# Later adaLN weights behind the projections, a smaller DMA ring, and k/v in the order of x

## The chip, the cores and the metric

The kernel runs on all eight cores of one Trainium2 chip. Every core works on one element of the batch, and no core talks to another. A run's time is in microseconds of device time, of the slowest core. All rows of the kernel before are of core 4, the slowest core of its profiled execution.

## What is computed

One layer of a diffusion backbone, per batch element: `x` is 2048 x 1024, `ctx` is 256 x 1024.

```python
sh_a, sc_a, g_a, sh_f, sc_f, g_f = split(silu(c) @ w_ada + b_ada, 6)      # adaLN of x
csh_a, csc_a, ... = split(silu(c_ctx) @ w_ada + b_ada, 6)                 # adaLN of ctx
hc = rmsnorm(ctx, norm_mix) * (1 + csc_a) + csh_a
hx = rmsnorm(x, norm_mix) * (1 + sc_a) + sh_a
# both through w_in: q, k (convolution of width 3, silu), v, o, gates of four
# mLSTM heads; q, k, v of a grouped attention with 8 query and 2 k/v heads
hm = mlstm_bidirectional(qm, km, vm, gates, state of the context)
y_m = merge(hm, sigmoid(o))
y_a = window_attention(rope(qa), rope(ka), va, ka_c, va_c, sink)          # |i - j| <= 128, and all of ctx
x = x + g_a * (concat(y_m, y_a) @ w_out)
h = rmsnorm(x, norm_ffn) * (1 + sc_f) + sh_f
a, val = split(h @ w_up, 2)
x = x + g_f * ((gelu(dwconv(a)) * val) @ w_down)
out = rmsnorm(x, final_norm)
```

`w_ada` has six parts of 1024 columns. Parts 0 and 1 are needed by the first norm; parts 2 to 5 (the gate of the attention half, shift, scale and gate of the channel mixer) are needed later.

## The kernel before

**The program.** Python generators describe streams of work: one loads x, one normalises a row block of 128 tokens (a tile), one projects a tile, and so on. Each `yield Req(engine, needs, banks, rings, when)` says what the next step needs. A planner, `KB.run`, plays all streams against estimated durations (`dur=`, `t_act`, `t_dve`, the DMA model in `KB.dma` and `KB.dmat`) and, step by step, takes the stream that could start first. So the order of instructions on every engine is written down at build time; on the chip each engine goes through its list in order and waits on semaphores. The estimates decide only this order.

**The first 200 us.** Weights arrive by the software queue, issued by POOL, which turns float32 into bf16 on the way: parts 1 and 0 of `w_ada` as eight buffers `wada0` of [128, 2, 1024], then `wkvg` (k and v of the attention, and the gates), `wqa`, the eight `wq` (q and k of the mLSTM, 128 columns each). When all of `wq` are issued, `ada_rest` loads the other sixteen quarters of `w_ada` (256 columns each, in `adst`, two buffers) and multiplies each with the two vectors (`fm_mm`). The two `adst` lie where `qTb`, the last half of q, comes to lie, and so the convolutions of j = 2 and 3 wait for `ada`, the end of `ada_rest`. In `w_ada`, [6, 128, 8, 1024], a quarter is eight runs of 256 numbers per partition.

SP issues the plain loads in one queue (`sp_loads`): x tiles 0 to 9, the two tiles of ctx, x tiles 10 to 15, through three buffers `xbuf`; the first four wait for blocks of `wada0`. `norm_tile` squares and sums a tile on ACT, takes the power on POOL, and scales on ACT into `xnb`, which frees the xbuf. `norm_group` transposes two or four tiles on PE and ACT and DVE write `hxT` with scale and shift. From `hxT`, `kvg_tile` makes k, v and gates of a tile (rope on DVE and POOL, then a DMA transpose from `krb` into `kaT`, issued by SP), `qa_tile` the queries (the same way, from `qrb` into `ya`), and `conv_piece` the mLSTM's q and k. The k/v tiles run in two lanes, tiles 0, 2, 4, ... and 1, 3, 5, ..., where tiles 0 and 1 are those of ctx.

**Behind that.** When all k, v and queries of the attention are made, `load_wq` loads `wv` and `wo`. Then come the attention (`attn_slot`, `attn_fin`), the projections of v and o, and the forward chain of mLSTM states; `gabc`, the gate of part 2 spread over the partitions, is made when all convolutions are done, and the o projection waits for it. From about 360 to 540 us the mLSTM outputs, the output projection and the second norm run, and from 540 on the channel mixer.

[...]

Of the kernel before, what the change touches and what calls it, by code (L numbers as in the profile page):

```python
# [16 lines left out]
D = 1024  # L17
# [11 lines left out]
ARENA = 207 * 1024  # L29
# [33 lines left out]
class KB:  # L63
    def __init__(self, n_dma_slots=16):
        self.nc = bass.Bass("TRN2", target_bir_lowering=False)
# [28 lines left out]
        self.dma_free = {"sp": 0.0, "pool": 0.0, "act": 0.0}  # L94
# [86 lines left out]
    def op(self, eng, fn, reads=(), writes=(), dur=0.2, accum=False):  # L181
# [10 lines left out]
        self.etime[tok] = t0 + dur + (0.2 if eng == "pe" else 0.04)  # L192
        return tok

    def dma(self, q, out, in_, reads=(), writes=(), kbytes=256, final=False):
# [18 lines left out]
        t0 = max(self.efree[q], est + 0.06)  # L214
# [9 lines left out]
    def dmat(self, out, in_, reads=(), writes=(), dur=2.5, issue=1.15):  # L224
# [20 lines left out]
        t0 = max(self.efree[q], est + 0.06)  # L245
        self.efree[q] = t0 + issue
        s = max(t0, self.dma_free[q])
        self.dma_free[q] = s + issue * 0.5
        self.etime[tok] = s + dur
# [134 lines left out]
def t_pe(n, cnt=1):  # L384
    return cnt * max(n / 2300.0, 0.058)


def t_act(n, ptr=0, psum=True):
    return ((172 if psum else 224) + n) / 1200.0 + 0.09 * ptr + 0.02


def t_dve(n):
    return 0.155 + n / 960.0


def t_stt(n):
    return 0.215 + n / 960.0


def t_pool(n):  # L400
    return 0.1 + n * 2.1e-3
# [12 lines left out]
def build():  # L414
# [14 lines left out]
    wada_d = inp("w_ada", [6, 128, KC, 1024])  # L429
# [81 lines left out]
    R_SZ = ARENA - R_AT  # L511
# [8 lines left out]
    wada0 = [kb.sb("wada0_%d" % i, [128, 2, 1024], BF16, QK_AT + 4096 * i) for i in range(8)]  # L520
# [8 lines left out]
    xbuf = [kb.sb("xbuf%d" % i, [128, D], F32, R3 + 4096 * i) for i in range(3)]  # L529
# [13 lines left out]
    assert R4 + 3328 <= ARENA, (R4 + 3328, ARENA)  # L543
# [4 lines left out]
    adst = [kb.sb("adst%d" % i, [128, KC, 256], BF16, a) for i, a in enumerate((QK_AT + 8192, QK_AT + 12288))]  # L548
# [24 lines left out]
    def rms_ops(src, skeys, si, junk, jkey, psum=False):  # L573
        kb.op("act", lambda e: e.activation(junk, src, AF.Square, scale=1.0 / 32.0, accum_out=stat[:, 0, si:si + 1]),  # L574
              reads=skeys, writes=[jkey, ("stat0", si)], dur=1.24)

    def pow_op(src, dst, n, skey, dkey):
        kb.op("pool", lambda e: e.tensor_scalar(dst, src, EPS, None, ALU.add), reads=[skey], writes=[dkey], dur=0.23)  # L578
        kb.op("pool", lambda e: e.tensor_tensor(dst, dst, nhalf[:, 0:n], ALU.pow), reads=[dkey, "nhalf"], writes=[dkey], dur=0.47 + 0.15 * n)
# [57 lines left out]
    def norm_bank(sis, xof_, dst, t0, hkeys, sc_i, sh_i, pat, xd, c0_, per, n):  # L637
# [15 lines left out]
        for eng in ("act", "dve"):  # L653
# [3 lines left out]
            for c in range(c0_, c0_ + per):  # L657
# [20 lines left out]
    def fm_mm(q, j0, nj, piece, pkeys):  # L678
# [8 lines left out]
        kb.op("pe", mm, reads=pkeys + ["sc2"], writes=[PS(b)], dur=0.03 * nj * KC)  # L687
# [36 lines left out]
    def rope(src, nh, t, dst, skey, dkey, t1, t2, k1, k2):  # L724
# [7 lines left out]
        for f in range(2):  # L732
# [145 lines left out]
    def conv_piece(j, g):  # L878
# [9 lines left out]
        yield Req("pe", hs, banks=1, when=lambda: j in wq_of and "qkcw" in kb.made and (j >= 4 or len(kmm) == 4 * NG + 4) and (j not in (2, 3) or "ada" in kb.made), rings=[R_acc], rank=0.0)  # L888
# [1012 lines left out]
```

How the kernel before makes its waits and increments, by code:

```python
            def emit(e, lst):  # L348
                for (waits, fn, inc) in lst:
                    for (k, v) in waits:
                        e.wait_ge(sems[k], v)
                    if fn is None:
                        continue
                    ins = fn(e)
                    ins.then_inc(sems[inc[0]], inc[1])
```

## Time and profile before

| | us |
|---|---|
| three runs: median (lowest to highest) | 996.1 (992.17 to 1111.3) |
| the profiled execution: span of the slowest core | 984.0 |
| spans of the eight cores | 976.5 to 984.0 |
| lies around the span, against the median | 12.1 |
| PE busy in the span | 828.8 (84%) |
| DVE, ACT, POOL busy | 607.8, 467.1, 373.1 |

The times are of whole executions, the profile is of one execution and one core. Busy times say how much work there is, not what sets the end; for that the rows below go by stages of the span and by what ended each wait.

### The profile page before, as it was taken

How to read it: one execution, taken by the hardware profiler on the slowest of the kernel's cores; microseconds unless marked ns; L12 is line 12 of the kernel's file. 1: busy time of each engine (PE TensorE's matmuls, PEld its weight loads, DVE VectorE, ACT ScalarE, POOL GpSimd, SP SyncE). 2: the span in 40 equal slices, each digit the busy share in tenths (PEclk: the TensorE clock that was granted, in tenths of full speed). 3: DMA queues.
4: the chain of work that ended last, by engine and by line, in shares of the span. 5: the costliest groups of instructions: out<-in, count | busy, mean ns of one | idle time of the engine just before them, and what ended most of it. 6: DMA issues, size and time to landing. Idle time of an engine off the chain costs nothing.

```text
span 984.0 us, 18564 instructions; the slowest of 8 cores (976.5 to 984.0 us)
## 1 busy us (share of the span) xinstructions
PE 828.8 (84%) x5658; PEld 453.4 (46%) x5658; DVE 607.8 (62%) x1191; ACT 467.1 (47%) x810; POOL 373.1 (38%) x454
## 2 busy tenths in 40 slices
PE   0163798889988785778789999999999999999995
PEld 0132465545444343344445555545555555555552
DVE  0041587877755657678767666556555665666777
ACT  0265744476765764668666442213422133222553
POOL 2143577647633537676632531003210033001244
PEclk9996899988999995889999999999999999999998
DMA  9989989750000317223224841113320133000124
GB/s 144 215 205 203 162 92 123 87 99 13 7 12 12 60 32 131 77 61 79 56 80 98 153 80 32 22 22 57 49 47 1 25 57 70 1 1 11 65 87 192
DMA packets 65166, 74.29 MB, mean 75 GB/s; under 512 B 32176, under 2 KB 48560, under 8 KB 64688
## 3 DMA queue, kind: packets, MB, share of 16 engines
q0 software_dynamic: 27008, 37.79, 25.8%
q1 hardware_dynamic: 38064, 35.32, 14.4%
q8 instruction: 50, 0.82, 0.3%
q14 instruction: 44, 0.36, 0.1%
HBM read 95.60 MB, written 8.39 MB: 106 GB/s over the span
## 4 chain that ended last, share of the span: by engine, by line
PE 66%; DMA 11%; issue 6%; ACT 6%; DVE 5%; POOL 3%; SPq 0%; ACTq 0%; DVEq 0%; POOLq 0%
PE pp L720 44%; PE pp L1744 16%; DMA xbuf<-x 4%; DMA wada<-w_ada 3%; PE pp L1270 2%; ACT pT L1246 2%; PE pp L1241 1%; DMA ymT<-ytm 1%; DMA xbuf<-ctx 1%; PE pp L645 1%; PE pp L1147 1%; POOL vwb L1134 1%; DMA kaT<-krb 1%; DMA gainh<-gain 1%; DMA adst<-w_ada 1%
## 5 line engine op out<-in xcount | busy, mean ns | idle before, releaser
L720 PE MATMUL pp<-hxT,wub 128*128 128x410 bf16 (+3 forms) x1760 | 325.7, 337 | 0.5 <-ACT ytm L1497 0.5
L720 PEld LDWEIGHTS pp<-hxT,wub 128*128 128x128 bf16 x1760 | 171.7, 98 | 143.8 <-issue 2.8
L1685 ACT ACTIVATE fac<-pp,ffcw 128x410 f32<-128x410 f32 (+1 forms) x110 | 75.9, 691 | 156.9 <-PE pp L720 156.7
L1750 DVE TENSOR_TENSOR x<-pp,x 128x512 f32<-128x512 f32 x128 | 87.2, 686 | 67.8 <-PE pp L1744 67.7
L1705 ACT ACTIVATE fac<-fac 128x410 f32<-128x410 f32 (+1 forms) x110 | 59.8, 543 | 117.3 <-DVE fac L1700 117.0
L1744 PE MATMUL pp<-wdb,qT 128*128 128x512 bf16 x384 | 103.7, 379 | 0.3 <-DVE kT L1707 0.2
L1696 DVE SCALAR_TENSOR_TENSOR fac<-pp,ffcw,fac 128x410 f32<-128x410 f32 (+2 forms) x110 | 70.3, 639 | 37.4 <-ACT fac L1685 36.7
L1744 PE MATMUL pp<-wdb,kT 128*128 128x512 bf16 x320 | 89.9, 379 | 0.4 <-PE pp L720 0.4
L210 POOL DMA_DIRECT2D wub<-w_up x22 | 12.3, 563 | 200.2 <-PE pp L720 200.2
L1246 ACT ACTIVATE pT<-pp 128x1024 bf16<-128x1024 f32 x78 | 77.0, 1031 | 15.2 <-PE pp L1241 15.0
L1700 DVE SCALAR_TENSOR_TENSOR fac<-pp,ffcw,fac 128x410 f32<-128x410 f32 (+1 forms) x110 | 70.9, 644 | 12.2 <-DVE fac L1696 0.9
L720 PE MATMUL pp<-hxT,wq 128*128 128x414 bf16 (+2 forms) x320 | 65.1, 353 | 0.8 <-DVE rt L734 0.5
L1744 PEld LDWEIGHTS pp<-wdb,qT 128*128 128x128 bf16 x384 | 37.4, 98 | 42.3 <-issue 1.1
L1644 POOL TENSOR_TENSOR wdb<-wdb,gfbc 128x1024 bf16<-128x1024 bf16 x22 | 47.0, 2156 | 24.8 <-DMA wdb<-w_down 24.7
L667 DVE TENSOR_SCALAR hxT<-pp,scsh 128x256 bf16<-128x256 bf16 (+1 forms) x73 | 27.7, 431 | 45.7 <-ACT hxT L664 45.5
L578 POOL TENSOR_SCALAR stat<-stat 128x1 f32<-128x1 f32 x50 | 13.8, 277 | 109.8 <-ACT xnb L574 51.6
L1160 POOL TENSOR_TENSOR Cst<-Cst,gd 128x516 f32<-128x516 f32 x34 | 38.2, 1123 | 27.1 <-DVE Cst L1154 24.7
L645 PE MATMUL pp<-identb,xnb 128*128 128x128 bf16 x144 | 14.7, 275 | 39.4 <-ACT xnb L618 30.3
L1707 DVE TENSOR_TENSOR qT<-fac,pp 128x410 bf16<-128x410 f32 (+1 forms) x60 | 34.6, 578 | 21.1 <-PE pp L720 12.6
L1744 PEld LDWEIGHTS pp<-wdb,kT 128*128 128x128 bf16 x320 | 31.1, 98 | 33.7 <-issue 1.2
L1134 POOL TENSOR_TENSOR vwc<-v,gd 128x516 bf16<-128x516 bf16 x32 | 33.8, 1061 | 32.2 <-ACT pT L1246 20.8
L574 ACT ACTIVATE xnb<-xbuf 128x1024 bf16<-128x1024 f32 x18 | 18.9, 1051 | 56.6 <-DMA xbuf<-x 50.9
(172 smaller groups left out, 1433.0 us busy)
## 6 DMA issues: line engine op xcount, KB each, us to landing
wub<-w_up POOLq DMA_DIRECT2D x22, 512.0 KB, 6.2
xbuf<-x SPq DMA_DIRECT2D x16, 512.0 KB, 8.6
adst<-w_ada POOLq DMA_DIRECT2D x16, 512.0 KB, 8.5
x<-x SPq DMA_DIRECT2D x16, 512.0 KB, 3.8
out<-x SPq DMA_DIRECT2D x16, 512.0 KB, 2.7
wdb<-w_down POOLq DMA_DIRECT2D x22, 256.0 KB, 7.0
wada<-w_ada POOLq DMA_DIRECT2D x8, 512.0 KB, 17.8
wq<-w_qk POOLq DMA_DIRECT2D x8, 256.0 KB, 12.4
```

The costliest lines, as they stand in the source:

```text
L720: ins = e.matmul(ps1(b)[:, c0:c0 + n], lhs(k), rhs(k), start=(k == 0), stop=(k == KC - 1))
L1134: kb.op("pool", lambda e: e.tensor_tensor(bufof[vk][:], V1(ti)[:], gd[:, 1, ti, d_, :].unsqueeze(2).to_broadcast([128, 4, 129]), ALU.mult) ...
L1160: kb.op(eng, lambda e: e.tensor_tensor(cs, cs, gd[:, 2, ti, d_, :].unsqueeze(2).to_broadcast([128, 4, 129]), ALU.mult), reads=[("Cst", d_) ...
L1246: kb.op("act", lambda e: e.activation(bufof[pk][:].rearrange("p a c -> p (a c)"), ps2(b), AF.Exp, scale=0.125), reads=[PS(b), PS(b + 1)], ...
L1644: kb.op("pool", lambda e: e.tensor_tensor(wd[:], wd[:], gfbc[:], ALU.mult), reads=[w] + GF, writes=[w], dur=2.2)
L1685: kb.op("act", lambda e: e.activation(ac[:, 0:m], ps1(ba)[:, o0 - i0:o1 - i0], AF.Identity, bias=ffcw[:, c, 3:4], scale=ffcw[:, c, 1:2]), ...
L1696: kb.op("dve", lambda e: e.scalar_tensor_tensor(ac[:, s:m], ps1(ba)[:, o0 - i0 - 1 + s:o1 - i0 - 1], ffcw[:, c, 0:1], ac[:, s:m], ALU.mult ...
L1700: kb.op("dve", lambda e: e.scalar_tensor_tensor(ac[:, 0:m - s2], ps1(ba)[:, o0 - i0 + 1:o1 - i0 + 1 - s2], ffcw[:, c, 2:3], ac[:, 0:m - s2 ...
L1705: kb.op("act", lambda e: e.activation(ac[:, 0:m], ac[:, 0:m], AF.Gelu_apprx_tanh), reads=[ak], writes=[ak], dur=t_act(m, 0, False))
L1707: kb.op("dve", lambda e: e.tensor_tensor(gt[:, o0:o1], ac[:, 0:m], ps1(bv)[:, 0:m], ALU.mult), reads=[ak, PS(bv)], writes=[GK(gk, g)], dur ...
L1744: ins = e.matmul(ps1(b), bufof[gk[i]][:, T * 128:(T + 1) * 128], bufof[ws[i]][:, half * 512:(half + 1) * 512], start=(i == 0), stop=(c == ...
L1750: kb.op("dve", lambda e: e.tensor_tensor(xs, ps1(b), xs, ALU.add), reads=[PS(b), ("x1_%d" % T, half)], writes=[("x1_%d" % T, half)], dur=t ...
```

## The change

- The software queue's descriptor memory is 4096 bytes per partition, and the arena grows from 211968 to 225088 bytes. The top 12288 bytes (`EX_AT`) hold the two `adst` and a fourth `xbuf`.
- `w_ada` lies in HBM as 24 blocks of 256 columns, [24, 128, 8, 256]. A block is one run of 2048 numbers per partition. Parts 1 and 0 are loaded as four blocks each, and `ada_first` multiplies each block by itself.
- `ada_rest` waits until `wo`'s load is issued, where it waited for all of `wq`. The convolutions of j = 2 and 3 no longer wait for `ada`.
- The two lanes of k/v tiles go through x tiles 0 to 9, the two of ctx, then x tiles 10 to 15.
- The planner's estimates are other numbers throughout, some 60 of them; the DMA model becomes one of two queues that share a rate (`flow`).

```diff
-ARENA = 207 * 1024
+SCRATCH = 4096
+ARENA = 225088
...
-        self.nc = bass.Bass("TRN2", target_bir_lowering=False)
+        self.nc = bass.Bass("TRN2", target_bir_lowering=False, dynamic_dma_scratch_size=SCRATCH)
...
-        t0 = max(self.efree[eng], est + 0.06)
+        t0 = max(self.efree[eng], est + 0.16)
...
+    def flow(self, q, t, cost):
+
+        s = max(t, self.dma_free[q])
+        o = "pool" if q == "sp" else "sp"
+        share = 0.4 if q == "sp" else 0.6
+        other = self.dma_free[o]
+        end = s + cost
+        if other > s:
+            end = s + cost / share
+            served = cost
+            if end > other:
+                served = (other - s) * share
+                end = other + cost - served
+            self.dma_free[o] = other + served
+        self.dma_free[q] = end
+        return end
...
-        self.efree[q] = t0 + (0.95 if q == "pool" else 0.45)
-        s = max(self.efree[q], self.dma_free[q])
-        rate = 300.0 if s > 50.0 else 210.0 if q == "pool" else 110.0
-        self.dma_free[q] = s + kbytes / rate
-        self.etime[tok] = self.dma_free[q] + 2.0
+        self.efree[q] = t0 + (0.75 if q == "pool" else 0.45)
+        self.etime[tok] = self.flow(q, self.efree[q], kbytes / 322.0) + 2.0
...
-    return ((172 if psum else 224) + n) / 1200.0 + 0.09 * ptr + 0.02
+    return (80 + n) / 1200.0 + 0.085 * ptr
...
-    return 0.155 + n / 960.0
+    return 0.067 + n / 960.0
...
-    wada_d = inp("w_ada", [6, 128, KC, 1024])
+    wada_d = inp("w_ada", [24, 128, KC, 256])
...
-    R_SZ = ARENA - R_AT
+    EX_AT = ARENA - 12288
...
-    wada0 = [kb.sb("wada0_%d" % i, [128, 2, 1024], BF16, QK_AT + 4096 * i) for i in range(8)]
+    wada0 = [kb.sb("wada0_%d" % i, [128, KC, 256], BF16, QK_AT + 4096 * i) for i in range(8)]
...
-    xbuf = [kb.sb("xbuf%d" % i, [128, D], F32, R3 + 4096 * i) for i in range(3)]
+    NXB = 4
+    xbuf = [kb.sb("xbuf%d" % i, [128, D], F32, R3 + 4096 * i if i < 3 else EX_AT + 8192) for i in range(NXB)]
...
-    adst = [kb.sb("adst%d" % i, [128, KC, 256], BF16, a) for i, a in enumerate((QK_AT + 8192, QK_AT + 12288))]
+    adst = [kb.sb("adst%d" % i, [128, KC, 256], BF16, a) for i, a in enumerate((EX_AT, EX_AT + 4096))]
...
-    for i in range(4):
-        kb.dma("pool", wada0[4 + i][:], wada_d[1][:, 2 * i:2 * i + 2, :], writes=["wada0_%d" % (4 + i)], kbytes=1024)
-    for i in range(4):
-        kb.dma("pool", wada0[i][:], wada_d[0][:, 2 * i:2 * i + 2, :], writes=["wada0_%d" % i], kbytes=1024)
+    for i in (4, 5, 6, 7, 0, 1, 2, 3):
+        kb.dma("pool", wada0[i][:], wada_d[i], writes=["wada0_%d" % i], kbytes=1024)
...
         for q in (1, 0):
-            ks = ["wada0_%d" % (4 * q + i) for i in range(4)]
-            yield Req("pe", ks + ["sc2", "badafm"], banks=1)
-            yield from fm_mm(q, 0, 8, lambda k, j, q=q: wada0[4 * q + k // 2][:, k % 2, j * 128:(j + 1) * 128], ks)
+            for i in range(4):
+                ks = ["wada0_%d" % (4 * q + i)]
+                yield Req("pe", ks + ["sc2", "badafm"], banks=1)
+                yield from fm_mm(q, 2 * i, 2, lambda k, j, w=wada0[4 * q + i]: w[:, k, j * 128:(j + 1) * 128], ks)
...
+    KORD = [NCT + t for t in range(10)] + [0, 1] + [NCT + t for t in range(10, NT)]
     for i in range(2):
-        sig.append((0.0, lane(range(i, NTT, 2), kvg_tile, i)))
+        sig.append((0.0, lane(KORD[i::2], kvg_tile, i)))
...
-        yield Req("pe", hs, banks=1, when=lambda: j in wq_of and "qkcw" in kb.made and (j >= 4 or len(kmm) == 4 * NG + 4) and (j not in (2, 3) or "ada" in kb.made), rings=[R_acc], rank=0.0)
+        yield Req("pe", hs, banks=1, when=lambda: j in wq_of and "qkcw" in kb.made and (j >= 4 or len(kmm) == 4 * NG + 4), rings=[R_acc], rank=0.0)
...
-        kb.dma("pool", buf[:], wada_d[q][:, :, qu * 256:(qu + 1) * 256], writes=[a], kbytes=1024)
+        kb.dma("pool", buf[:], wada_d[4 * q + qu], writes=[a], kbytes=1024)
...
-        yield Req("pool", when=lambda: all(j in wq_of for j in JORD))
+        yield Req("pool", when=lambda: "wo" in kb.last_w)
...
-        "w_ada": _blocks(f(w_ada)[0], 1024),
+        "w_ada": _blocks(f(w_ada)[0], 256),
```

## Rows read from the trace of the kernel before

**Rows 1.** Stages of core 4: length, then busy time and count of each engine.

```profile
core 4: us, PE busy (x) PEld busy (x) DVE busy (x) ACT busy (x) POOL busy (x), PEclk, DMA share, GB/s
...
40.00:73.00 33.00, 15.79 (x80) 8.25 (x80) 11.36 (x27) 18.71 (x29) 11.59 (x23) 0.99 0.90 204
73.00:116.00 43.00, 20.39 (x184) 13.57 (x184) 14.08 (x37) 25.74 (x37) 17.91 (x28) 0.74 1.14 196
116.00:200.00 84.00, 74.24 (x646) 46.98 (x646) 64.73 (x174) 42.35 (x86) 58.47 (x79) 0.97 0.91 97
200.00:360.00 160.00, 141.94 (x1278) 73.21 (x1277) 105.25 (x178) 109.06 (x151) 74.07 (x73) 0.95 0.18 33
360.00:540.00 180.00, 139.13 (x1025) 81.13 (x1024) 130.61 (x325) 118.80 (x260) 108.56 (x140) 0.88 0.37 81
540.00:960.00 420.00, 419.53 (x2253) 219.83 (x2252) 261.38 (x423) 137.32 (x226) 81.98 (x78) 1.00 0.24 47
```

**Rows 2.** Chain that ended last, 0 to 130 us: start, length, what.

```profile
72.87 12.55 DMA xbuf<-ctx
...
90.10 7.24 DMA xbuf<-x
```

**Rows 3.** Waits of SP's queue, 60 to 120 us: total, times, longest.

```profile
SPq L351 <- ACT xnb L618: 30.5, 11, 7.8
```

**Rows 4.** Tile adst: duration min/median/max in ns, first and last start.

```profile
L210 POOL DMA_DIRECT2D adst<-w_ada x16: 882/939/976, 72.9 to 185.4; - x16
...
  DMA adst<-w_ada: 3.8, 4
...
DMA to landing us min/median/max: 6.1/8.5/23.3
```

**Rows 5.** Tile xbuf: the same columns.

```profile
L574 ACT ACTIVATE xnb<-xbuf x18: 1039/1056/1057, 29.6 to 112.6; 128x1024 bf16<-128x1024 f32 x18
...
L618 ACT ACTIVATE xnb<-xbuf,stat x18: 1132/1138/1149, 32.0 to 115.0; 128x1024 bf16<-128x1024 f32 x18
L210 SPq DMA_DIRECT2D xbuf<-x x16: 327/328/338, 20.2 to 103.2; - x16
...
DMA to landing us min/median/max: 3.9/8.8/19.9
```

**Rows 6.** The page's DMA issues: KB each, median us to landing.

```profile
wub<-w_up POOLq DMA_DIRECT2D x22, 512.0 KB, 6.2
...
x<-x SPq DMA_DIRECT2D x16, 512.0 KB, 3.8
```

**Rows 7.** Tile wkvg: the k/v projection of the x tiles.

```profile
L720 PE MATMUL pp<-wkvg,hxT x128: 276/279/289, 125.6 to 190.1; 128*128 128x272 bf16 x128
```

**Rows 8.** Timeline of PE, 135 to 138 us.

```profile
135.41 2.02 PE L720 MATMUL pp<-wkvg,hxT 128*128 128x272 bf16 x16
137.26 0.54 PE L685 MATMUL pp<-sc,adst 128*128 128x2 bf16 x16
137.67 1.91 PE L720 MATMUL pp<-hxTc,wq 128*128 128x256 bf16 x16
```

**Rows 9.** Timeline of PE, 38 to 56 us.

```profile
54.28 1.87 PE L645 MATMUL pp<-identb,xnb 128*128 128x128 bf16 x16 [14.40 <-ACT xnb L618]
```

**Rows 10.** Timeline of ACT, 46 to 50 us.

```profile
46.73 1.06 ACT L574 ACTIVATE xnb<-xbuf 128x1024 bf16<-128x1024 f32 x1 [8.86 <-DMA xbuf<-x]
...
47.78 1.46 ACT L664 ACTIVATE hxT<-pp,scsh 128x256 bf16<-128x256 bf16 x3
```

**Rows 11.** Tile krb: its transposes on SP.

```profile
L241 SPq DMA_TRANSPOSE kaT<-krb x18: 1093/1127/2457, 119.1 to 198.4; - x18
```

**Rows 12.** Tile gabc: who makes it.

```profile
L994 ACT COPY gabc<-pp x2: 587/598/610, 260.2 to 265.4; 128x512 f32<-128x512 f32 x2
```

**Rows 13.** Waits of SP's queue, whole span.

```profile
SPq L351 <- POOL krb L737: 19.1, 6, 7.4
```

**Rows 14.** The page's DMA queues: packets, MB, share.

```profile
q0 software_dynamic: 27008, 37.79, 25.8%
```

More of the change, by code:

```diff
@@ L222, in dma, with dmat @@
         return tok
-    def dmat(self, out, in_, reads=(), writes=(), dur=2.5, issue=1.15):
+    def dmat(self, out, in_, reads=(), writes=(), dur=1.8, issue=1.2):
         reads = list(reads)
@@ L244, in dmat @@
         self._commit(tok, reads, writes)
-        t0 = max(self.efree[q], est + 0.06)
+        t0 = max(self.efree[q], est + 0.16)
         self.efree[q] = t0 + issue
-        s = max(t0, self.dma_free[q])
-        self.dma_free[q] = s + issue * 0.5
-        self.etime[tok] = s + dur
+        self.etime[tok] = self.flow(q, t0, dur) + 1.2
         return tok
@@ L384, in t_pe @@
 def t_pe(n, cnt=1):
[L385 removed]
+    return cnt * max(n / 2400.0 + 0.0025, 0.056)
 def t_act(n, ptr=0, psum=True):
[L389 removed]
+    return (80 + n) / 1200.0 + 0.085 * ptr
 def t_dve(n):
[L393 removed]
+    return 0.067 + n / 960.0
 def t_stt(n):
[L397 removed]
+    return 0.127 + n / 960.0
 def t_pool(n):
[L401 removed]
+    return 0.02 + n * 2.4e-3
 GW = 410
@@ L574, in rms_ops @@
         kb.op("act", lambda e: e.activation(junk, src, AF.Square, scale=1.0 / 32.0, accum_out=stat[:, 0, si:si + 1]),
-              reads=skeys, writes=[jkey, ("stat0", si)], dur=1.24)
+              reads=skeys, writes=[jkey, ("stat0", si)], dur=1.04)
     def pow_op(src, dst, n, skey, dkey):
-        kb.op("pool", lambda e: e.tensor_scalar(dst, src, EPS, None, ALU.add), reads=[skey], writes=[dkey], dur=0.23)
-        kb.op("pool", lambda e: e.tensor_tensor(dst, dst, nhalf[:, 0:n], ALU.pow), reads=[dkey, "nhalf"], writes=[dkey], dur=0.47 + 0.15 * n)
+        kb.op("pool", lambda e: e.tensor_scalar(dst, src, EPS, None, ALU.add), reads=[skey], writes=[dkey], dur=0.25)
+        kb.op("pool", lambda e: e.tensor_tensor(dst, dst, nhalf[:, 0:n], ALU.pow), reads=[dkey, "nhalf"], writes=[dkey], dur=0.35 + 0.16 * n)
     def rstd_op(si):
         pow_op(stat[:, 0, si:si + 1], stat[:, 1, si:si + 1], 1, ("stat0", si), ("stat1", si))
-    R_xbuf = Ring([("xbuf%d" % i) for i in range(3)])
+    R_xbuf = Ring([("xbuf%d" % i) for i in range(NXB)])
     R_xnb = Ring([("xnb%d" % i) for i in range(NXN)])
-    xof = {("xbuf%d" % i): xbuf[i] for i in range(3)}
+    xof = {("xbuf%d" % i): xbuf[i] for i in range(NXB)}
     xnof = {("xnb%d" % i): xnb[i] for i in range(NXN)}
@@ L695, in ada_first @@
         for q in (1, 0):
-            ks = ["wada0_%d" % (4 * q + i) for i in range(4)]
-            yield Req("pe", ks + ["sc2", "badafm"], banks=1)
-            yield from fm_mm(q, 0, 8, lambda k, j, q=q: wada0[4 * q + k // 2][:, k % 2, j * 128:(j + 1) * 128], ks)
+            for i in range(4):
+                ks = ["wada0_%d" % (4 * q + i)]
+                yield Req("pe", ks + ["sc2", "badafm"], banks=1)
+                yield from fm_mm(q, 2 * i, 2, lambda k, j, w=wada0[4 * q + i]: w[:, k, j * 128:(j + 1) * 128], ks)
         kb.made.add("adaf")
-        M0, M1 = [("modfm", 0, 0)], [("modfm", 1, 0)]
+        M0, M1 = [("modfm", 0, j) for j in (0, 2, 4, 6)], [("modfm", 1, j) for j in (0, 2, 4, 6)]
         yield Req("dve", M0 + M1)
@@ L748, in kvg_tile @@
         if ti < NCT:
-            kb.op("dve", lambda e: e.tensor_copy(krb[i2][:], ps1(b)[:, 0:128]), reads=[PS(b)], writes=["krb%d" % i2], dur=0.25)
+            kb.op("dve", lambda e: e.tensor_copy(krb[i2][:], ps1(b)[:, 0:128]), reads=[PS(b)], writes=["krb%d" % i2], dur=0.2)
         else:
@@ L753, in kvg_tile @@
         kb.op("act", lambda e: e.copy(va1[:, ti, :, 0:64], ps1(b)[:, 128:256].rearrange("p (h d) -> p h d", h=2)),
-              reads=[PS(b)], writes=[("va1", ti)], dur=0.27)
+              reads=[PS(b)], writes=[("va1", ti)], dur=0.16)
         kb.give(b)
         yield Req("sp", ["krb%d" % i2])
-        kb.dmat(kaT[:, ti * 128:(ti + 1) * 128].unsqueeze(1), krb[i2][:], reads=["krb%d" % i2], writes=[("kaT", ti)], dur=2.2, issue=0.4)
+        kb.dmat(kaT[:, ti * 128:(ti + 1) * 128].unsqueeze(1), krb[i2][:], reads=["krb%d" % i2], writes=[("kaT", ti)], dur=0.7, issue=1.1)
         kb.made.add(("kv", ti))
@@ L924, in conv_piece @@
             yield Req("pool", [tk])
-            kb.op("pool", lambda e: e.tensor_tensor(th[:, 0:m], th[:, 0:m], ac[:, 0:m], ALU.mult), reads=[tk, ak], writes=[tk], dur=0.2 + m * 2.1e-3)
-            kb.op("pool", lambda e: e.tensor_tensor(dst, th[:, 0:m], ac[:, 0:m], ALU.add), reads=[tk, ak], writes=[dk], dur=0.2 + m * 2.1e-3)
+            kb.op("pool", lambda e: e.tensor_tensor(th[:, 0:m], th[:, 0:m], ac[:, 0:m], ALU.mult), reads=[tk, ak], writes=[tk], dur=t_pool(m))
+            kb.op("pool", lambda e: e.tensor_tensor(dst, th[:, 0:m], ac[:, 0:m], ALU.add), reads=[tk, ak], writes=[dk], dur=t_pool(m))
         else:
@@ L1134, in make_vw @@
         kb.op("pool", lambda e: e.tensor_tensor(bufof[vk][:], V1(ti)[:], gd[:, 1, ti, d_, :].unsqueeze(2).to_broadcast([128, 4, 129]), ALU.mult),
-              reads=[V1K(ti), (V1K(ti), "ones"), ("gd", 1)], writes=[vk], dur=1.05)
+              reads=[V1K(ti), (V1K(ti), "ones"), ("gd", 1)], writes=[vk], dur=1.0)
     def pairv(b, w):
@@ L1310, in scale_wout @@
             kb.op(eng, lambda e, k=k: e.tensor_tensor(wout[k][:], wout[k][:], gabc[:], ALU.mult),
-                  reads=["wout%d" % k, ("gabc", 0), ("gabc", 1)], writes=["wout%d" % k], dur=2.2 if eng == "pool" else 1.3)
+                  reads=["wout%d" % k, ("gabc", 0), ("gabc", 1)], writes=["wout%d" % k], dur=2.3 if eng == "pool" else 1.2)
             kb.made.add("wout%d" % k)
```

60 lines of the change are left out of this document (30 added, 30 removed).

## The prediction

> **What bounds the kernel now.** I read the stages first, then the chain, then the tiles on it. By stages [rows 1], PE leaves 17.2 us idle in 40 to 73, 22.6 in 73 to 116, 9.8 in 116 to 200, 18.1 in 200 to 360, 40.9 in 360 to 540 and only 0.5 in the 420 us of the channel mixer. So the last stage is matmul time and can't shrink; what a change can win lies ahead of 540, and this change works ahead of 200. From 73 to 116 the DMA share is 1.14, the highest of the table, while PE is busy for 20.4 of 43 us at a granted clock of 0.74. There the chain runs through loads of ctx and x, which take 12.55 and 7.24 us each [rows 2], and SP, which issues them, waits in 11 places and 30.5 us for ACT to free an xbuf [rows 3]. The reader is to see a ring of three buffers whose loads come back slowly. What slows them is in the same stretch: the later adaLN loads start at 72.9 [rows 4], when eight of the 18 row blocks have yet to be loaded, and nothing needs their weights for a long time. A load of an xbuf lands after 8.8 us in the median and 19.9 at most [rows 5]; the same 512 KB of x, loaded again later into x1, land after 3.8 [rows 6]. From 116 on PE is busy for 88% and works off what piled up, first of all the k/v projections of all sixteen x tiles, none of which runs before 125.6 [rows 7], because each lane of `kvg_tile` begins with a context tile and those are loaded after ten x tiles.
>
> **The base.** The profiled execution spans 984.0 us; the median of the runs is 996.1, so 12.1 us lie around the span. I work in the span and add 12.1 at the end.
>
> **The x stream: 15 us earlier.** Now the last eight loads are issued from 72.9 [rows 2] to 103.2 [rows 5], one per 4.3 us, and the last normalisation ends at 115.0 + 1.1 = 116.1. With the sixteen loads moved behind `wo`, and a fourth xbuf, ACT sets the pace: 1.06 + 1.14 us for the norm [rows 5], and about 0.73 for its share of the transposed copies, which [rows 10] has as 1.46 for two tiles; say 3.0 per tile. Eight tiles behind a first landing at 72.9 + 3.8 end at 100.7, which is 15.4 earlier; I take 15. Lower bound: landings stay at 8.8 and the fourth buffer alone stretches the ring, 4.3 x 3/4 = 3.2 per tile, so 72.9 + 8.8 + 25.8 = 107.5 and a gain of 8.6. Upper bound: the norm alone, 2.2 per tile, end at 94.3, a gain of 22. I take the middle because ACT's copies can't leave this stretch. Work that follows the last x tile moves with it, as long as the backlog of PE behind it is the same; the next term is about that backlog.
>
> **k/v in the order of x: 7 us.** Two k/v tiles take PE 137.26 - 135.41 = 1.85 us [rows 8]. Ten x tiles come ahead of the context ones, so up to 9.3 us leave the dense stretch behind 116 and fall into idle time. I take 7, as the last few tiles will meet a busy PE anyway; bounds 0 and 9.3.
>
> **First tiles and 256-column blocks: 3 us.** PE stands for 14.4 us until 54.28 [rows 9], because ACT waits 8.86 us for the third x load with the copies of the first two tiles queued behind it [rows 10]. With blocks of 256 columns the adaLN products are done a few microseconds earlier, and the planner's new DMA model, which makes these early loads later, can put those copies first. What PE could then do early is k/v and query work of two tiles, so 3 us; bounds 0 and the 8.9 of ACT's wait.
>
> **Clock: 3 us.** In 73 to 116, 20.4 us of PE work ran at 0.74 [rows 1]. [...]
>
> **Less traffic beside the transposes: 3 us.** Of the 9.8 us of PE idle in 116 to 200, 3.8 are waits for the adaLN weights themselves [rows 1, 4]; the rest mixes with rope tiles that wait for their DMA transposes. Bounds 0 and 9.8.
>
> **What the moved work costs: 2.5 us.** Sixteen products of 137.67 - 137.26 = 0.41 us [rows 8] make 6.6 us. The loads are spread evenly over 72.9 to 185.4 [rows 4], so 38% of this lies ahead of 116 in idle time today and will lie in dense time: 2.5 us. Bounds: 0, and 6.6 plus the same 3.8 of waits. POOL issues each in 0.94 us now [rows 4], 15 us in all; they move from the stretch ahead of 185 to the one behind `wo`, where POOL is busy for 74 of 160 us [rows 1], so 0 there too. The loads' consumers have room: k/v ends near 170 instead of 198 [rows 11], the four quarters that `gabc` needs are two rounds of two buffers, 19 us at 8.5 + 1 each (a w_up load of the same size lands after 6.2 [rows 6]), and `gabc` is made at 260.2 now [rows 12], 232 when shifted, because it waits for all convolutions. All sixteen take 76 us, until 246; their last user, the second norm, comes far behind. The condition that held j = 2 and 3 back until `ada` falls away, too: PE gets more to choose from, cost 0.
>
> **Measured durations: 0, with wide bounds.** They reorder everything ahead of 540. If the mLSTM stage (22.7% idle) became as dense as the attention stage (11.3%), 20.5 us would be won; if attention became as loose as mLSTM, 18.3 lost [rows 1]. Behind 540 PE has no gap to move.
>
> **Sum.** 15 + 7 + 3 + 3 + 3 - 2.5 = 28.5, a span of 955.5 and a time of 967.6, so **968**.
>
> **The rivals.** *The stream stays slow.* x keeps 8.6, k/v meets a busy PE, no other gain arrives and the moved loads cost 2.5 + 3.8: 2.3 us in all, 994. For it speaks that the weights of q and k still load in this stretch; against it, that landing without company is less than half [rows 5, 6].
> *Given back.* The start wins its 28.5, and the new order loses 18.3 in the attention stage: 986. For it speaks that PE there is busy for 142 of 160 us beside ACT with 109 [rows 1]; against it, that this is still mostly PE's work, which starts earlier.
> *SP's queue fills up (slower than before).* Ten k transposes now stand between the x loads in SP's order. Each takes 1.13 us to issue [rows 11] and holds SP until POOL has made `krb`: 3.2 us in the mean of six such waits, 7.4 at most [rows 13]. The x loads behind it stand as long. At the mean, ten cost 43 and the time is 1011; at the longest, 85 and 1053; the middle is 1032. It decides from 2.9 us per transpose on, where the 28.5 are used up. Against it: the fourth xbuf gives SP one tile of lead, and SP waits for ACT rather than POOL in this stretch today [rows 3].
> [...]
> [...]
>
> **How the numbers follow.** About 2%, 20 us, is what a measurement of this kernel tells from no change. The forecast has 0.72, nearly all of it below 976; the slow stream 0.12, given back 0.10, SP's queue 0.04, the ring 0.02. Faster by over 2%: 0.70. Within 2%: 0.25 (both middle cases, the forecast's upper end, the low end of SP's queue). Slower: 0.05. The range reaches from 943 (the forecast with the 20.5 of a denser mLSTM stage and some of the x stream's upper bound) to 990, which takes in what is given back and leaves out the slow stream and the two slower cases.
>
> **What would show it.** [...] The last x load is issued near 90 and normalised near 101; the DMA share of that stretch falls under 1. k/v products start near 50 and end near 170. The adaLN products come in 170 to 250 without waits on DMA. The stages behind (160, 180, 420 us long) keep their lengths within 10. The prediction is wrong if x loads still land after 8 us, if SP waits for POOL's `krb` between them, or if the attention or mLSTM stage changes its length by more than the start wins.

## The result, and the profile after

The changed kernel takes 982.3 us (median of 4 runs, 979.62 to 986.02) against 995.6 for the kernel before in the same comparison: a ratio of 0.987, with a 95% interval of 0.984 to 0.990. It is 13 us faster, less than half of the forecast 28.5, and inside the 2% that was to count as no change. The profiled execution spans 981.8 us, 970 to 976 on the seven other cores, and took 983.3 as a whole. So 1.5 us lie around the span, as in the timed runs of the kernel before (995.54 with a slowest core of 994.0): the 12.1 of the base is not time around the span. The profiled execution of the kernel before, 984.0, was a quicker one than the median run. The medians of the eight spans, 981.5 and 972.2, differ by 9.

The stages of the slowest core, as in [rows 1] (length; busy time and count of each engine; granted clock; DMA share):

```profile
core 5: us, PE busy (x) PEld busy (x) DVE busy (x) ACT busy (x) POOL busy (x), PEclk, DMA share, GB/s
40.00:73.00 33.00, 22.11 (x111) 12.09 (x110) 11.14 (x30) 17.20 (x28) 11.66 (x21) 0.84 1.05 208
73.00:116.00 43.00, 31.22 (x227) 19.77 (x225) 28.70 (x75) 32.95 (x55) 26.07 (x39) 0.92 0.72 162
116.00:200.00 84.00, 75.14 (x499) 42.35 (x500) 66.96 (x148) 54.02 (x97) 44.48 (x63) 0.94 0.33 57
200.00:360.00 160.00, 134.75 (x1387) 72.32 (x1385) 105.15 (x172) 97.47 (x134) 84.42 (x84) 0.93 0.51 72
360.00:540.00 180.00, 139.78 (x1014) 80.79 (x1015) 123.34 (x319) 115.73 (x251) 98.53 (x131) 0.88 0.33 77
540.00:960.00 420.00, 419.00 (x2247) 219.28 (x2246) 262.80 (x424) 136.54 (x225) 81.75 (x78) 1.00 0.24 47
```

From 40 to 116 PE does 17 us more than before, and the DMA share of the second line is 0.72 instead of 1.14. That is the start as forecast. But from 200 to 360 PE works 134.8 us where it worked 141.9, and from 360 to 540 it is as loosely filled as before: what was done early left holes later, not an earlier end.

The same tiles as in [rows 4, 5, 7], of the changed kernel (duration min/median/max in ns, first and last start), with the products of the attention's last step:

```profile
L630 ACT ACTIVATE xnb<-xbuf,stat x18: 1135/1148/1153, 33.4 to 118.8; 128x1024 bf16<-128x1024 f32 x18
L228 SPq DMA_DIRECT2D xbuf<-x x16: 327/332/1210, 20.7 to 109.3; - x16
...
DMA to landing us min/median/max: 3.9/9.5/22.3
...
L733 PE MATMUL pp<-wkvg,hxT x128: 277/279/434, 44.3 to 171.7; 128*128 128x272 bf16 x128
...
L697 PE MATMUL pp<-sc,adst x256: 163/163/177, 201.8 to 326.3; 128*128 128x2 bf16 x128
L228 POOL DMA_DIRECT2D adst<-w_ada x16: 527/591/600, 179.8 to 313.8; - x16
...
L1284 PE MATMUL pp<-va,pT x624: 190/193/247, 178.9 to 368.2; 128*128 128x65 bf16 x156
```

And of the kernel before (core 4) the one line that [rows 1 to 14] lack:

```profile
L1270 PE MATMUL pp<-va,pT x624: 190/193/262, 200.7 to 365.9; 128*128 128x65 bf16 x156
```

On these two cores the attention starts 22 us earlier and ends 2 later (3 earlier by the medians below). k/v runs from 44 to 172, as forecast, but the x stream ends no earlier than before, and the adaLN products, forecast to be done by 246, run until 326. The software queue moved its 37.79 MB in fewer than half of the 27008 packets of [rows 14]:

```profile
q0 software_dynamic: 12672, 37.79, 24.4%
```

For all kernels of this study, medians over the eight cores of what such tile lines give, in us. "v/o asked" is the issue of `wv`; "o last" the last output-gate projection; "att. end" the last product with the exps; "mLSTM" the first masked score tile `sTm`; "out" the products with `wout`; "w_up last" the last product with w_up. Times are medians of all runs; ratios are to the kernel before, timed beside each (995.6, 995.5 for e1 to e4, 992.7 for f, 993.2 for g), and leave runs with a slowed die out.

| kernel | time | ratio, 95% | last norm | v/o asked | o last | att. end | mLSTM | out first | out last | w_up last |
|---|---|---|---|---|---|---|---|---|---|---|
| before | 995.6 | 1 | 117.3 | 203.9 | 361.1 | 367.1 | 363.1 | 389.8 | 524.4 | 954.0 |
| changed | 982.3 | .987 (.984–.990) | 118.2 | 177.1 | 338.0 | 364.1 | 340.9 | 378.2 | 518.2 | 947.5 |
| e1 | 964.6 | .970 (.964–.976) | 116.5 | 175.4 | 330.9 | 351.8 | 336.8 | 368.6 | 510.4 | 934.1 |
| e2 | 965.9 | .972 (.964–.979) | 122.9 | 191.7 | 336.6 | 353.8 | 342.1 | 370.5 | 507.5 | 930.6 |
| e3 | 986.7 | .988 (.978–.999) | 109.0 | 164.7 | 338.2 | 347.1 | 343.1 | 368.8 | 514.8 | 945.5 |
| e4 | 980.1 | .985 (.978–.992) | 119.8 | 186.2 | 336.8 | 365.5 | 340.9 | 382.8 | 518.0 | 949.0 |
| f0 | 969.1 | .977 (.974–.980) | 105.8 | 203.4 | 346.2 | 369.8 | 348.9 | 374.9 | 507.9 | 939.5 |
| f1 | 989.2 | .995 (.991–.998) | 105.8 | 203.3 | 363.9 | 357.9 | 365.9 | 395.8 | 531.5 | 954.7 |
| f2 | 994.3 | 1.000 (.995–1.004) | 106.8 | 207.2 | 371.6 | 365.6 | 373.6 | 402.8 | 532.5 | 964.0 |
| f3 | 981.1 | .989 (.987–.992) | 106.5 | 196.7 | 358.3 | 352.3 | 360.3 | 389.5 | 519.6 | 950.8 |
| g1 | 969.6 | .978 (.975–.982) | 112.2 | 202.8 | 328.6 | 356.6 | 332.9 | 378.4 | 513.8 | 937.5 |
| g2 | 976.6 | .985 (.982–.989) | 106.0 | 203.8 | 337.0 | 374.6 | 343.0 | 379.2 | 517.8 | 941.3 |
| g3 | 972.1 | .982 (.978–.985) | 115.1 | 207.9 | 335.5 | 359.9 | 340.7 | 382.8 | 519.6 | 943.1 |
| g4 | 963.5 | .971 (.968–.975) | 117.2 | 206.1 | 325.9 | 360.3 | 329.8 | 371.1 | 506.0 | 930.0 |

Read across the second line: 26.8 us are won when `wv` is asked for, 23 are left at the last output-gate projection, 3 at the end of the attention, 6 at the last output tile and at the last product with w_up. So the place to look is the attention.

### The profile page after: what moved, and what is told of

It is laid out like the page before. It is cut to its first block, busy times and chain, and to the rows that moved or that the text cites. A ratio compares the mean times of both kernels' runs of the same rounds, so it can differ in the third digit from the quotient of the medians.

```text
span 981.8 us, 18576 instructions; the slowest of 8 cores (969.6 to 981.8 us)
## 1 busy us (share of the span) xinstructions
PE 838.2 (85%) x5658; PEld 455.9 (46%) x5658; DVE 617.0 (63%) x1197; ACT 468.6 (48%) x810; POOL 367.4 (37%) x454
## 3 DMA queue, kind: packets, MB, share of 16 engines
q0 software_dynamic: 12672, 37.79, 24.4%
## 4 chain that ended last, share of the span: by engine, by line
PE 66%; DMA 11%; DVE 6%; issue 6%; ACT 5%; POOL 5%; SPq 1%; DVEq 0%; POOLq 0%; ACTq 0%
PE pp L733 43%; PE pp L1758 15%; DMA xbuf<-x 4%; DMA wada<-w_ada 3%; DMA ymT<-ytm 3%; PE pp L1284 2%; PE pp L1255 2%; ACT pT L1260 1%; DMA wv<-w_v 1%; PE pp L657 1%; PE pp L1161 1%; DVE pT L1265 1%; POOL vwb L1148 1%; DVE hsum L1491 1%; PE pp L1136 1%
## 5 line engine op out<-in xcount | busy, mean ns | idle before, releaser
L733 PE MATMUL pp<-hxT,wub 128*128 128x410 bf16 (+3 forms) x1760 | 325.9, 337 | 0.1
L1719 ACT ACTIVATE fac<-fac 128x410 f32<-128x410 f32 (+1 forms) x110 | 59.9, 544 | 117.3 <-DVE fac L1714 117.2
L228 POOL DMA_DIRECT2D wub<-w_up x22 | 12.3, 562 | 205.6 <-PE pp L733 205.5
L1710 DVE SCALAR_TENSOR_TENSOR fac<-pp,ffcw,fac 128x410 f32<-128x410 f32 (+2 forms) x110 | 70.3, 639 | 28.6 <-ACT fac L1699 26.8
L733 PE MATMUL pp<-hxT,wq 128*128 128x414 bf16 (+2 forms) x320 | 62.3, 344 | 5.0 <-DVE hxT L679 4.3
L733 PE MATMUL pp<-wout,ymT 128*128 128x512 bf16 x128 | 37.9, 424 | 10.5 <-DMA ymT<-ytm 7.3
L733 PEld LDWEIGHTS pp<-hxT,wq 128*128 128x128 bf16 x320 | 30.6, 99 | 29.7 <-issue 8.9
L1265 DVE TENSOR_TENSOR pT<-pT,mneg 128x1024 bf16<-128x1024 bf16 x30 | 33.6, 1127 | 16.0 <-ACT pT L1260 16.0
```

Source lines behind the costliest of these rows:

```text
L733: ins = e.matmul(ps1(b)[:, c0:c0 + n], lhs(k), rhs(k), start=(k == 0), stop=(k == KC - 1))
L1265: kb.op("dve", lambda e: e.tensor_tensor(bufof[pk][:].rearrange("p a (g t) -> p (a g) t", g=4), bufof[pk][:].rearrange("p a (g t) -> p (a ...
L1710: kb.op("dve", lambda e: e.scalar_tensor_tensor(ac[:, s:m], ps1(ba)[:, o0 - i0 - 1 + s:o1 - i0 - 1], ffcw[:, c, 0:1], ac[:, s:m], ALU.mult ...
L1719: kb.op("act", lambda e: e.activation(ac[:, 0:m], ac[:, 0:m], AF.Gelu_apprx_tanh), reads=[ak], writes=[ak], dur=t_act(m, 0, False))
```

## The experiments

Why would the attention not end earlier? Its exps lie in a ring of buffers `pT`, five for each tile and freed only by that tile's last products. Two more join in a stream that the change left as it was:

```
    def more_pT():
        yield Req("pool", when=lambda: "ada" in kb.made and len(cdone) == NPIECE)
        R_pT.give("pT5")
        R_pT.give("pT6")
```

These two lie where the convolutions had their tanh buffers, so they need `cdone`. "ada", the end of the late adaLN products, cost nothing before: it came at 197.5 and the last convolution's tanh at 259.6. Now the tanh is done at 228, and "ada" comes at 324.

**e1: the ring without "ada".**

```
-        yield Req("pool", when=lambda: "ada" in kb.made and len(cdone) == NPIECE)
+        yield Req("pool", when=lambda: len(cdone) == NPIECE)
```

> The changed kernel, but the two spare exp buffers (pT5, pT6) join the ring when the last convolution is done, no longer also when the last adaLN product is done. Theory 'ring': the attention of the changed kernel ends as late as before (364 against 367, though the projections start 27 earlier) because these two buffers come at 326 instead of near 235; with them early its tiles come every 10 to 11 us instead of 12 from 240 on, the last product with the exps ends near 350 to 355, and the kernel takes 968 to 974. Rival 'order': the tiles are paced by what is placed between them on TensorE and ScalarE, so the attention still ends within 3 of 364 and the time is 979 to 985.

964.6, 18 us below the changed kernel, and the attention ends at 351.8: the theory of the ring, a little better than it said. The attention's last products in 240 to 330 and 330 to 372, first of the changed kernel (core 5), then of e1 (core 2); 40 products are a tile, 32 the first and the last:

```profile
240.00:330.00 90.00, 9.66 (x280) 9.13 (x280) 0.98 0.61 82
330.00:372.00 42.00, 8.82 (x152) 8.32 (x152) 0.80 0.31 51
```

```profile
240.00:330.00 90.00, 11.02 (x320) 10.32 (x320) 1.00 0.55 85
330.00:372.00 42.00, 6.23 (x112) 5.90 (x112) 0.74 0.53 92
```

Eight tiles instead of seven in the first stretch, and three instead of four left over. PE's list shows the ring, too: in the changed kernel each of the tiles 2 to 12 (counted from 0) begins behind the last product of the tile before it, as five buffers force; in e1 tiles 5, 7, 9 and 11 to 15 begin ahead of it. The late adaLN products end even later in e1 (334), so it isn't their place that held the attention but the condition tied to them. Behind the attention e1 gains more: the stages of core 2,

```profile
360.00:540.00 180.00, 149.72 (x1035) 84.91 (x1035) 126.99 (x317) 119.49 (x261) 100.71 (x133) 0.92 0.37 85
540.00:960.00 420.00, 409.51 (x2183) 212.82 (x2181) 265.66 (x419) 134.94 (x223) 83.52 (x85) 0.99 0.23 51
```

have PE busy for 10 us more in 360 to 540, partly with w_up products that the changed kernel does behind 540, where 9.5 us of PE's work are gone. Of the 1760 w_up products 292 begin before 540 in e1 and 219 in the changed kernel (medians of the cores).

**e2: the late loads asked for early again.**

```
-        yield Req("pool", when=lambda: "wo" in kb.last_w)
+        yield Req("pool", when=lambda: all(j in wq_of for j in JORD))
```

> The changed kernel, but the late adaLN blocks are asked for as before, as soon as the eight q/k blocks are, so that only the new memory, the block form, the k/v order and the durations are left of the change. Theory 'late products hold the attention': adaLN products end near 190 again, the spare exp buffers come with the last convolution near 245, the attention ends near 352 to 358; against that the start gives back 8 to 15 of its 27, as 4 MB run beside x again and the wait for these blocks comes back; 976 to 986. Rival 'the place of these loads makes the whole start gain': the start is back at its old times, v/o weights asked for near 200 and the time 990 to 997. Rival 'the place is worth nothing': within 3 of 982 with the start unmoved (v/o weights asked for near 177).

965.9, better than every forecast in it. v/o are asked for at 191.7, 14.6 later than in the changed kernel, the x stream ends 5 later, and yet the attention ends at 353.8 and the time is that of e1. So what the later place of the loads brings at the start, 15 us, is worth nothing at the end, and its side effect on the ring cost 16.

**e3: the old durations.** All `dur=`, the functions `t_*` and the model of the queues (`flow`) as before; the rest changed.

> The changed kernel, but planned with the old durations and the old model of the DMA queues; memory, loads, blocks and k/v order stay changed. My forecast put this part at 0, with 20 either way. Theory 'ring' and theory 'late products': the measured durations do nothing, 977 to 988 and the attention still ends near 364. Rival 'order': the new order is what holds the attention back, so that with the old one the attention ends 10 or more earlier and the time is 965 to 974. Third reading: the new durations are themselves part of the gain, and without them the time is 988 to 1000.

986.7 with a wide interval that takes in the changed kernel's: the durations are worth nothing that can be told. The milestones did move: x ends at 109, v/o are asked for at 164.7 and the attention ends at 347, 17 earlier, as 'order' would have it. The first output tile comes as early as in e1 (368.8), but the last one gains only 3 of it and the last w_up product 2, and 222 w_up products begin before 540, hardly more than in the changed kernel. So an early end of the attention does not shorten the kernel by itself.

**e4: k/v in the old order.**

```
-        sig.append((0.0, lane(KORD[i::2], kvg_tile, i)))
+        sig.append((0.0, lane(range(i, NTT, 2), kvg_tile, i)))
```

> The changed kernel, but k/v in the old order (both context tiles first). Theory: the start gain of 27 comes from the k/v products that now fill TensorE from 44 on instead of 128; without the new order the v/o weights are asked for near 195 to 204 instead of 177. What the end loses is less, since the start gain is mostly given back before the end of the attention: 983 to 990. Rival 'the start gain is from the lighter traffic': v/o weights still asked for near 180, time 980 to 984.

The request for v/o comes 9.1 later (186.2, between the two theories), close to the upper bound that the prediction had for this part, 9.3, and the time is 980.1: no loss.

**f0: TensorE in place of the transposing DMAs.** The 66 `dmat` become `transposes` into a PSUM bank and a copy by DVE (`krb`, `ymT`) or ACT (`ya`).

> The changed kernel with its 66 transposing DMAs done on TensorE (the products of four 128x128 transposes took 0.38 in the changed kernel) and a copy out of PSUM on VectorE or ScalarE. A ground for the next three, and a test by itself: 48 x 0.38 + 18 x 0.1 is 20 us more on TensorE, some 13 of it in stretches that TensorE fills; against that the wait from a tile's last value to its transposed form, 3.9 (9.5 beside w_up loads), falls to near 1 for the tiles behind the attention. If the cost wins: 988 to 1000. If the first transposes of the mLSTM tiles beside w_up were a price: 972 to 982.

969.1, 13 us below the changed kernel (11 by the ratios), though its v/o weights are asked for as late as before (203) and its attention ends latest of all so far (369.8). The first output tile comes 5 us behind that, where the changed kernel takes 14. In the changed kernel (core 5) the chain that ended last reads (start, length, what):

```profile
369.54 0.70 DVE yat L1298
370.41 2.77 SPq L256
373.33 9.47 DMA ymT<-ytm
382.80 0.45 issue
383.25 3.59 PE pp L733 x8
```

The first transposing DMA of an mLSTM tile takes 9.47 us (8.57 to 10.29 on the eight cores). Three w_up loads had been asked for at 369.25; the median of the sixteen is 2.7:

```profile
DMA to landing us min/median/max: 2.4/2.7/9.5
```

In f0 (core 5) the same step is four products on PE and a copy, from 375.1 to 377.0:

```profile
L605 PE MATMUL pp<-identb,ytm x64: 216/218/314, 375.1 to 503.4; 128*128 128x128 bf16 x64
...
L761 DVE COPY ymT<-pp x16: 410/416/425, 376.6 to 503.7; 128x512 bf16<-128x512 bf16 x16
```

So four blocks take 1.9 us here by PE and a copy, against 2.4 at the least by the transposing DMA. f0 changes every order too, so how much of its gain this step is stays open.

**f1: f0 with e1's edit.**

> f0 with the two spare exp buffers given at the last convolution (the edit of e1). Theory 'ring': the same lever moves this kernel, whose order is another: attention ends 8 to 14 earlier than in f0 and the time is 8 to 18 less. Rival 'order' (e1's gain came of a luckier order): within 4 of f0.

Half of it came. The attention ends 11.9 us earlier, as in e1 (12.3), so the ring is what holds it in both. But the time is 20 us above f0, 18 points of a thousand by the ratios. The output-gate projections of core 2, first f0, then f1:

```profile
L733 PE MATMUL pp<-wo,hxT x128: 376/379/634, 281.4 to 348.0; 128*128 128x512 bf16 x128
```

```profile
L733 PE MATMUL pp<-wo,hxT x128: 376/379/634, 314.8 to 363.5; 128*128 128x512 bf16 x128
...
L1019 ACT COPY gabc<-pp x2: 585/585/585, 313.4 to 315.1; 128x512 f32<-128x512 f32 x2
```

They begin right behind `gabc`, which needs the first four late adaLN quarters. Two of these are loaded at once, and the next load has to wait until PE comes to a product that frees a buffer (waits of POOL in f1, 200 to 400 us: total, times, longest):

```profile
POOL adst L228 <- PE pp L697: 42.0, 4, 17.7
```

PE had the products late in its list, among the attention and projections that the freed ring lets come first, and POOL stood for 42 us. mLSTM tiles start when the last output-gate projection is done: 363.9, then 365.9. The last blocks of `wout` are loaded behind the same projection, and the first output tile (395.8) follows the last of them to be scaled (done at 394.7, medians).

The late projections hold the attention, too. `attn_slot` asks for `T <= PACE * work[0] / WORK + 1`: tile T may begin when its share of the convolutions and projections is placed. Counted from PE's lists, this held tiles 13 to 15 in f1, f2 and f3, and from tile 2 on none in the other kernels of the table. In f1 (core 2) tile 13 begins at 320.84, behind the third output-gate projection, 15 us after the last products of tile 12 began:

```profile
305.75 2.36 PE L1295 MATMUL pp<-va,pT 128*128 128x65 bf16 x40 [1.75 <-ACT pT L1271]
...
314.82 3.96 PE L733 MATMUL pp<-wo,hxT 128*128 128x512 bf16 x16
...
319.02 1.89 PE L733 MATMUL pp<-wo,hxT 128*128 128x512 bf16 x8
320.84 0.82 PE L1266 MATMUL pp<-ya,kaT 64*128 64x512 bf16 x6
```

**g2: f1 with those projections freed.**

```
-    diag = kb.sb("diag", [128, D], F32, R1)
+    diag = kb.sb("diag", [128, D], F32, EX_AT + 8192)
-        yield Req("pe", hk_ + ["wo"], ..., when=lambda: v_free(t + NCT) and "gabc" in kb.made and "gain" in kb.made)
+        yield Req("pe", hk_ + ["wo"], ..., when=lambda: v_free(t + NCT) and "gain" in kb.made)
```

> f1 with the diagonal from which the gate row is spread moved out of the projections' buffers into the memory of the fourth x buffer, so that the output-gate projections no longer wait until the gate row is made of the late adaLN products. In f1 the first of them came at 316 (238 in the changed kernel) and the last at 364. Theory: they come from near 285 on and end near 345, the attention ends 355 to 365, and f1's 989 falls to 962 to 975. Rival: what held f1 is the waiting of TensorE and GpSimd for the late blocks themselves (42 and 47 in f1), which stays: 982 to 992.

976.6, just above the theory's range; the ratio falls from 0.995 to 0.985. The projections run from 222 and end 27 earlier, so `gabc` had held them. (The 42 and 47 in the expectation are one wait, POOL's, counted at both ends.) The attention, though, ends at 374.6, 17 later than in f1 and outside what was expected; that PE and ACT now have the projections to do in between is my reading, not shown.

**g1: f0 with the late loads early (the edit of e2).**

> f0 with the late adaLN blocks asked for early, as in e2, so that their products, the spare exp buffers and the gate of the output-gate projections no longer come after 300. Theory 'two ends': the mLSTM tiles start 3 to 5 behind the last output-gate projection and the first output tile needs the end of the attention as well; f0 has 346 and 370, f1 364 and 358. With both free: attention ends 348 to 356, projections 333 to 340, the time 950 to 962. Rival 'place of the loads': late loads spare the start, so early ones cost it 8 or more, and the time is 968 to 978.

969.6, the same as f0. That lies in the rival's range, but not for its reason: the start loses nothing (v/o asked for at 202.8 against 203.4). So neither theory holds. Both ends are free (projections 328.6, attention 356.6, some 13 to 18 earlier than in f0), but the first output tile comes 45 behind the first mLSTM tile instead of 26. Two ends do not suffice as an account.

**f2 and f3: two variations of f1.** f2 has the edit of e4. f3:

```
-    pT_at = [... five at R3 ...] + [R4 + 3328, R4 + 3328 + 2048]
+    pT_at = [... five at R3 ...] + [R4 + 3328, R4 + 3328 + 2048] + [EX_AT + 8192 + 2048 * i for i in range(2)]
+    def more_pT2():
+        yield Req("pool", when=lambda: xs_done())
+        for i in range(2):
+            R_pT.give("pT%d" % (7 + i))
```

> f1 with k/v in the old order. With the late buffers (e4) the order of k/v moved the request for the v/o weights by 9 and the time by nothing. Theory 'given back': it is worth something as soon as the attention can follow: 5 to 10 more than f1. Rival: the attention is paced from behind, and what the start gains is worth nothing here either; within 3 of f1.

> f1 with two exp buffers more, in the memory of the fourth x buffer once the last x tile is normalised: 7 from the first attention tile on, 9 from the last convolution on. If the ring still holds the attention after e1's edit, its end moves again by 5 to 12 and the time by 3 to 8. Rival 'order': with seven buffers the pace is set by what lies between the tiles on TensorE and ScalarE; within 3 of f1.

f2 is 5 points of a thousand above f1, the lower end of 'given back': attention and projections both end 8 us later. f3 is 5 below f1, and the attention ends 5.6 earlier, but so do the projections, and in both kernels tile 13 begins at 320.8. As the last three tiles follow the projections in f1 to f3, neither run tells what the start or the ring is worth by itself.

**g3 and g4: two variations of g1.** g3 has k/v in the old order, g4 `NXB = 3`.

> g1 with k/v in the old order: if nothing is given back behind it any more, the 7 of my forecast for this order should show, 4 to 10 above g1; if the tiles are paced from behind, within 3 of g1.

> g1 with three x buffers, as before. My forecast gave the x stream 15 with the fourth buffer as a part of it. If it is worth something: the last x tile is normalised 4 to 10 later than in g1 and the time is 3 to 8 above. If ScalarE's own pace sets it: within 2 of g1 in both.

g3 is 2.6 us above g1, in a place where less is given back: the rival, by a little. g4's x stream ends 5 later than g1's, as the first reading had it, and the time is 6 *lower*, as neither had it.

## Why the prediction was wrong

**The step that failed** is "the loads' consumers have room ... all sixteen take 76 us, until 246; their last user, the second norm, comes far behind". They took 124 us, and their last user was not the second norm: `more_pT` waited for them and held two of the attention's seven buffers back from about 230 to 324. At the end of the attention that had given back all but 3 of the 26.8 us, and no output tile begins before this end. e1 shows it: the one condition is worth 18 us, and without it the kernel takes 964.6, where 968 was forecast; e2, where the loads come early enough for it, agrees with 16. Freeing the buffers is shown as the cause of the attention's end (e1, e2, f1); that the rest of e1's 18 (projections 7 earlier, 73 more w_up products ahead of 540) follows from it, and is not a luckier order, is argued only, and e3, where the attention ends at 347.1 and the time stays, speaks against so simple a path. f1 shows that the same lever can end in a loss. The kernel before with five buffers to the end was not measured.

**The 76 us** were mis-sized. I had rounds of two buffers, 9.5 each. Landings were shorter than the 8.5 assumed (a median of 6.7), but each buffer is handed back by a product that stands in PE's list among attention and projections, and the next load stands in POOL's list among its products, one round per 16 us (124 by eight). The cost of the products was too low as well: PE is busy with each for 0.53, with all for 8.5, now all in the dense stage, where I took 2.5 from 0.41 each, the distance of two starts in [rows 8].

**The rival "given back"** (986, chance 0.10) is what happened, by its time and its stage. Its mechanism, a looser order from the new durations, is not: with the old ones (e3) the time is the same.

**The x stream** was my largest term, 15 us, and it was 0: the last tile is normalised at 118 as before. Loads of an xbuf issued from 72 on are eased (6.0 us to land in the median, 8.6 before), but the ten ahead of them take 15.2 where they took 9.7, so that the median of all is 9.5: by its own sign ("x loads still land after 8 us") the prediction is wrong here. SP waits less for ACT and for POOL than in [rows 3, 13], but still first for ACT (first line 60 to 120 us, second line the whole span):

```profile
SPq L364 <- ACT xnb L630: 20.2, 8, 5.4
...
SPq L364 <- POOL krb L750: 3.6, 3, 2.6
```

"ACT sets the pace, 3.0 per tile" left out what else would stand in ACT's list once k/v and convolutions moved in among the norms. Here a tile is squared at 84.36 and scaled, which frees its xbuf, at 90.82, behind two convolutions and a copy for k/v that each wait, while the power it needs is ready at 86.6:

```profile
84.36 1.05 ACT L586 ACTIVATE xnb<-xbuf 128x1024 bf16<-128x1024 f32 x1
...
87.45 0.70 ACT L915 ACTIVATE acc<-pp,qkcw 128x410 f32<-128x410 f32 x1 [1.95 <-PE pp L733]
88.85 0.70 ACT L915 ACTIVATE acc<-pp,qkcw 128x410 f32<-128x410 f32 x1 [0.70 <-PE pp L733]
89.86 0.55 ACT L936 ACTIVATE cth<-acc 128x410 f32<-128x410 f32 x1 [0.31 <-DVE acc L924]
90.66 0.27 ACT L766 CAST va<-pp 128x128 bf16<-128x128 f32 x1 [0.25 <-DVE kt L747]
90.82 1.15 ACT L630 ACTIVATE xnb<-xbuf,stat 128x1024 bf16<-128x1024 f32 x1
```

In parts the term was there: the loads out of the way are worth 4.7 at the last norm (e2), a fourth buffer 5 (g4); the new order takes 9 (e3). No kernel here shows that the last norm matters for the end: f0 has it 12 earlier than the changed kernel and asks for v/o 26 later, g4 has it 5 later than g1 and is faster.

**k/v in the order of x** was right at its place, 9.1 of 7 forecast (e4), and worth 0 at the end with the ring held (e4), 2.6 with it free (g3). With it the start as a whole came to 26.8 of 28.5, by other terms than I had.

**The clock's 3 us** in the sum are shown by no run: none parts what a busier PE does to the clock from all else that moved. What the two traces show is a granted clock of 0.92 instead of 0.74 in 73 to 116, with PE busy for 31.2 us instead of 20.4, and of 0.84 instead of 0.99 in 40 to 73, with PE busy for 22.1 instead of 15.8. If what is lost is put at the busy time times what the clock lacks to 1, an estimate from these numbers, the first stretch lost 5.3 before and 2.5 now, a gain of 2.8, and the second 0.16 before and 3.54 now, a loss of 3.4. For the two together nothing is won. **First tiles:** the wait of 14.40 [rows 9] is gone, and the first k/v product comes at 44.3. **Transposes:** PE is idle for 8.9 us in 116 to 200 where it was for 9.8, about 1 of the 3.

**Measured durations:** 0 within a wide interval, as forecast, though they move steps ahead of 540 by up to 17 us. **SP's queue** did not show: 3.6 us of waits for `krb`. **The smaller DMA ring** has 0.02 among the chances, but no run shows that its size can hold POOL: each late load was issued by POOL in 0.59 us at the median, 0.60 at most.

**The sum itself** added gains of the first 200 us and let them pass to the end. What stands between is a set of conditions (the ring, `gabc`, the last projection, the end of the attention), and the next stage starts with the latest. How much of a gain reaches the end goes with the w_up products that begin before 540: 139 in f2 (994.3), 171 in the kernel before, 219 in the changed one, 262 in f0, 292 in e1 and 316 in g4 (963.5). What stays open is why the first output tile follows the first mLSTM tile by 26 to 32 us in the kernel before, e1 to e3 and f0 to f3, and by 36 to 46 in the changed kernel, e4 and g1 to g4. In the kernel before, f1 to f3 and g2 it begins within 2 us of the last scaled block of `wout`; in e4 it waits for the transposing DMA of the last attention tile (14 to 16 us on cores 0, 2, 5 and 7), in the others for the first transposed mLSTM tile. In the second group the projections end 24 to 38 ahead of the attention, in the first 24 at most, so that in the second the first mLSTM tiles share PE, ACT and DVE with more of its last tiles. That they slow each other was not tried.

## What to carry to other kernels

When a step is moved, search for every condition that names its end, not only for the work that reads its data: here one word in a `when` was worth more than all that the move brought. Follow a gain stage by stage to the step that starts the next one, and ask of each stage which of its conditions comes last once the gain is there. Where a greedy planner writes the order, an edit shifts milestones by 10 us and more in either direction, so judge a part by removing it in more than one surrounding.

## What the hardware showed that was not expected

A transposing DMA that takes 2.7 us in the median took 9.47 beside three loads of w_up (8.57 to 10.29 on the eight cores); one of the attention in e4, issued among such loads, took 15.87 on core 2. A late adaLN load whose quarter lies in one piece costs POOL 0.59 us to issue instead of 0.94 [rows 4]; the loads of w_up, whose form did not change, cost 0.55 before and 0.54 now, so this is not the smaller ring.
